# Eleven raw weight buffers and five split pairs instead of thirteen and four, in an encoder step on eight cores

## The chip, the cores and the metric

The kernel runs on all 8 cores of one Trainium2 chip. The cores compute different token windows with the same program and do not exchange data. The metric is the time of one execution in microseconds of device time, which is that of the slowest core. Smaller is better.

## The reference

One inference step of a small encoder with model width 1024: an mLSTM layer with a gated convolutional FFN, then shared keys and values, then a stick-breaking attention layer with a second FFN and a final norm. What matters here is the FFN, which runs twice with its own weights:

```python
def conv_ffn(x, g_norm, w_up, w_conv, b_conv, w_down, prev):
    T = x.shape[1]
    u = rmsnorm(x, g_norm) @ w_up
    a = u[..., :D_FF]
    val = u[..., D_FF:]
    ext = jnp.concatenate([prev.astype(a.dtype), a], axis=1)
    acc = b_conv
    for i in range(CONV_WIDTH):
        acc = acc + w_conv[i] * ext[:, i:i + T]
    h = jax.nn.gelu(acc.astype(jnp.float32)) * val.astype(jnp.float32)
    return h.astype(x.dtype) @ w_down, ext[:, -(CONV_WIDTH - 1):]
```

The up matrix is 1024 x 5632 and the down matrix 2816 x 1024, both in float32.

## The kernel before

Each core holds 128 tokens and streams every weight from HBM once. A **block** is 128 partitions x 1024 float32 (512 KB). There are 196 blocks in the run that is profiled, numbered in the order in which TensorE uses them: 32 of the first layer (`wk`, `wv`, `wq`, `wo`, `wout`, the last eight of which are called out 0 to 7 below), 66 of the first FFN, 8 + 8 + 8 + 8 of the keys, queries, values and output of the attention, and 66 of the second FFN. The FFN works in 11 groups g of 256 hidden columns. A group has four up blocks, up g.0 to up g.3, and two down blocks; the down blocks are used two groups late, so TensorE's order in a group is up g.0 to g.3, down 2(g-2), the transposition T(g) of the group's result, down 2(g-2)+1. In the block order the first FFN is followed directly by the key blocks `wka`.

**Two kinds of buffer.** A block lands in one of `NRAW` raw buffers (`wraw`), in turn, by block number modulo `NRAW`. Some blocks are used from there in float32: out, the keys, the queries, the values and the odd down blocks. The others, the up blocks and the even down blocks (5 of 6 in an FFN group; in the first layer `wk` and `wv` too), are **split**: ScalarE copies the block into a rounded high part (`whi`, line 1037), VectorE subtracts it from the raw block into a low part (`wlo`, line 1317), and TensorE uses both parts in three fast matmuls in place of a slow float32 one. The pairs of parts sit in `NSP` buffers, again in turn.

**Who frees what.** SyncE issues the loads strictly in block order. Block b waits for the buffer of block b - NRAW:

```python
                    b = FIRST[r] + o
                    if b - NRAW in SPLIT:
                        dma.wait_ge(w_split, SPLIT[b - NRAW] + 1)
                    elif b >= NRAW:
                        multiplied(dma, b - NRAW)
```

So a raw buffer is free when its block has been split (for a split block) or multiplied (for another). ScalarE's copy of split s waits for the block's landing, and for TensorE to be done with split s - NSP (`split_until`, lines 1029 to 1038).

**The order of the work around a split** is written out by hand. In the stage ahead of an FFN (the loop over out m, in the second half over the attention's output blocks) both engines split the first `NSP` blocks of the FFN, one after each output block. In the FFN, ScalarE's order in group g is

```python
                    split_until(min(ahead + NSP + 1, end))
                    ...  gel(g-1): the gelu of group g-1, line 1088
                    split_until(min(ahead + NSP + 3, end))
                    ...  tok(g): the copy of group g's result out of PSUM, line 1098
                        split_until(min(ahead + NSP + 4, end))
                    ...  hb(g-1): the rounding of the hidden rows, line 1105
```

where `ahead` is the number of splits that TensorE has used up when it begins group g. T(g) on TensorE (line 705) needs tok(g). VectorE's order (conv, `ahead + 5`, hidden, `ahead + 8`, low part of hidden) has its numbers written out and does not depend on `NSP`.

Of the kernel before, what the change touches and what calls it, by code (L numbers as in the profile page):

```python
# [70 lines left out]
OFF_VA = OFF_KA + H  # L71
OFF_QB, OFF_VB, OFF_OB, OFF_FFNB = 0, 8, 16, 24
NB = OFF_FFNB + len(FFN_BLOCKS)
NRAW, NSP = 13, 4
BANKS = 8
STAT_LAG = 2
NSQ, NSQ0 = 8, 3
# [1923 lines left out]
```

## Time and profile before

| what | us |
|---|---|
| median of 3 runs | 437.32 (436.86 to 437.38) |
| the profiled execution, whole | 439.3 |
| its span, slowest core (core 3) | 437.5 |
| its spans over all cores | 433.3 to 437.5 |
| TensorE busy, core 3 | 412.5 |
| ScalarE busy, VectorE busy | 231.7, 271.8 |
| HBM traffic of a core | 111.49 MB, mean 255 GB/s |

Times in rows are microseconds from the start of core 3's span. The first FFN runs from about 141 to 248, the second from about 320 to 427; the out loop before the first ends at about 141, the loop over the attention's output blocks before the second at about 320. The releaser in square brackets is what ended the idle time of the engine before a row.

### The profile page before, as it was taken

What the parts mean: (1) busy time and instruction counts of PE and PEld (TensorE: products, weight loads), DVE (VectorE), ACT (ScalarE), POOL (GpSimd) and SP (SyncE); (2) the same over time, 40 slices, a digit from 0 to 9 for tenths busy, and PEclk for the clock granted to TensorE, in tenths of its full rate; (3) what the DMA queues carried; (4) which work ended last, traced back from release to release, by engine and by line L of the source; (5) the groups of instructions that cost most, each with busy time, mean ns of one, the idle gap of its engine ahead of it and who ended that gap; (6) DMA issues with size and microseconds to landing.
All of it is one profiled execution on the core that took longest, in us unless ns stands there. A gap on an engine that the chain in (4) does not pass through costs nothing.

```text
span 437.5 us, 5937 instructions; the slowest of 8 cores (433.3 to 437.5 us)
## 1 busy us (share of the span) xinstructions
PE 412.5 (94%) x2147; PEld 327.1 (75%) x2147; DVE 271.8 (62%) x518; ACT 231.7 (53%) x382; POOL 13.1 (3%) x32
## 2 busy tenths in 40 slices
PE   3999999999999989999999899999999999999980
PEld 3776878899989767777766699767987677677750
DVE  4935656014366799999897211044748998999842
ACT  2925435030545876676774360054558767667731
POOL 3200010000000100000000000000000000000000
PEclk9999999999999999999999999999999999999996
DMA  7999457043668999999999999975899999999701
GB/s 189 305 311 305 147 133 241 14 131 121 194 190 260 264 315 335 336 305 337 342 328 309 335 322 347 283 266 191 228 233 290 337 314 335 323 342 313 267 7 53
DMA packets 32340, 111.49 MB, mean 255 GB/s; under 512 B 3848, under 2 KB 5144, under 8 KB 32304
## 3 DMA queue, kind: packets, MB, share of 16 engines
q1 hardware_dynamic: 30560, 105.98, 76.0%
q0 software_dynamic: 1600, 4.79, 3.8%
q8 instruction: 19, 0.31, 0.3%
q10 hardware_dynamic: 144, 0.26, 0.2%
q14 instruction: 17, 0.14, 0.1%
HBM read 109.14 MB, written 1.89 MB: 254 GB/s over the span
## 4 chain that ended last, share of the span: by engine, by line
PE 81%; DVE 6%; DMA 5%; ACT 4%; issue 2%; SPq 0%; ACTq 0%; DVEq 0%
PE banks L653 16%; PE banks L716 7%; PE banks L695 7%; PE banks L697 7%; PE banks L696 7%; PE banks L770 5%; PE banks L771 5%; PE banks L772 5%; DMA wraw<-in_down 3%; PE banks L678 3%; ACT whi L1037 2%; PE banks L718 2%; PE banks L705 2%; PE banks L720 2%; PE banks L719 2%
## 5 line engine op out<-in xcount | busy, mean ns | idle before, releaser
L1317 DVE TENSOR_TENSOR wlo<-wraw,whi 128x1024 fp32r<-128x1024 f32 x121 | 144.8, 1221 | 19.1 <-ACT whi L1037 15.8
L1037 ACT ACTIVATE whi<-wraw 128x1024 fp32r<-128x1024 f32 x121 | 126.5, 1052 | 42.0 <-PE banks L697 39.3
L695 PE MATMUL banks<-whi,xf 128*128 128x512 f32 x176 | 77.0, 438 | 0.4 <-DVE wlo L1317 0.4
L697 PE MATMUL banks<-whi,xf 128*128 128x512 f32 x176 | 69.8, 396 | 0.0
L696 PE MATMUL banks<-wlo,xf 128*128 128x512 f32 x176 | 69.8, 396 | 0.0
L770 PE MATMUL banks<-whi,xhl 128*128 128x512 f32 x96 | 39.8, 415 | 5.5 <-DVE wlo L1329 5.5
L695 PEld LDWEIGHTS banks<-whi,xf 128*128 128x128 f32 x176 | 33.2, 188 | 11.9 <-issue 5.1
L716 PE MATMUL banks<-wraw,hid 128*128 128x512 f32 x88 | 42.0, 593 | 0.0
L696 PEld LDWEIGHTS banks<-wlo,xf 128*128 128x128 f32 x176 | 33.2, 189 | 10.7 <-issue 3.8
L697 PEld LDWEIGHTS banks<-whi,xf 128*128 128x128 f32 x176 | 33.1, 188 | 8.1
L771 PE MATMUL banks<-wlo,xhl 128*128 128x512 f32 x96 | 39.0, 406 | 0.0
L772 PE MATMUL banks<-whi,xhl 128*128 128x512 f32 x96 | 38.8, 404 | 0.0
L653 PE MATMUL banks<-xn,wraw 128*128 128x128 f32 x256 | 29.2, 275 | 0.0
L653 PEld LDWEIGHTS banks<-xn,wraw 128*128 128x128 f32 x256 | 29.1, 192 | 0.1
L770 PEld LDWEIGHTS banks<-whi,xhl 128*128 128x128 f32 x96 | 18.7, 195 | 10.6 <-issue 6.0
L718 PE MATMUL banks<-whi,hb 128*128 128x512 f32 x44 | 20.2, 459 | 3.8 <-DVE hb L1415 2.5
L771 PEld LDWEIGHTS banks<-wlo,xhl 128*128 128x128 f32 x96 | 18.7, 195 | 4.6 <-issue 0.2
L772 PEld LDWEIGHTS banks<-whi,xhl 128*128 128x128 f32 x96 | 18.7, 195 | 4.6
L716 PEld LDWEIGHTS banks<-wraw,hid 128*128 128x128 f32 x88 | 15.2, 190 | 9.2 <-issue 8.6
L1088 ACT ACTIVATE gel<-acc,par 128x128 f32<-128x128 f32 x44 | 15.0, 388 | 12.5 <-DVE acc L1397 12.5
L1098 ACT ACTIVATE tok<-banks,rstd 128x512 f32<-128x512 f32 x22 | 15.0, 683 | 5.5 <-PE banks L697 5.5
L720 PE MATMUL banks<-whi,hb 128*128 128x512 f32 x44 | 17.6, 400 | 0.0
(225 smaller groups left out, 538.5 us busy)
## 6 DMA issues: line engine op xcount, KB each, us to landing
wraw<-in_up SPq DMA_DIRECT2D x88, 512.0 KB, 10.3
wraw<-in_down SPq DMA_DIRECT2D x44, 512.0 KB, 12.6
wraw<-in_wv SPq DMA_DIRECT2D x8, 512.0 KB, 21.4
wraw<-in_wo SPq DMA_DIRECT2D x8, 512.0 KB, 5.3
wraw<-in_wout SPq DMA_DIRECT2D x8, 512.0 KB, 4.7
wraw<-in_wka SPq DMA_DIRECT2D x8, 512.0 KB, 16.6
wraw<-in_wqb SPq DMA_DIRECT2D x8, 512.0 KB, 9.6
wraw<-in_wva SPq DMA_DIRECT2D x8, 512.0 KB, 8.5
```

The costliest lines, as they stand in the source:

```text
L653: ins = mm(out, wraw[:, b % NRAW, k * P:(k + 1) * P], src[:, k0 + k, :], start=(first and k == 0), stop=(last and k == n - 1))
L695: mm(out, xf[:, i, 0, :], hi, start=(i == 0), stop=False)
L696: mm(out, xf[:, i, 0, :], lo, start=False, stop=False)
L697: ins = mm(out, xf[:, i, 1, :], hi, start=False, stop=(i == KT - 1))
L716: return mm(y[c], hid[:, g % 3, 1, :], wraw[:, b % NRAW, cols], start=False, stop=(f == FT - 1))
L718: mm(y[c], hb[:, g % 3, 0, :], hi, start=first, stop=False)
L720: return mm(y[c], hb[:, g % 3, 1, :], hi, start=False, stop=False)
L770: mm(outs[t], xhl[:, k, 0, toks], hi, start=(k == 0), stop=False)
L771: mm(outs[t], xhl[:, k, 0, toks], lo, start=False, stop=False)
L772: ins = mm(outs[t], xhl[:, k, 1, toks], hi, start=False, stop=(k == KT - 1))
L1037: a(whi[:, s % NSP, :], wraw[:, c % NRAW, :], ACT.Copy).then_inc(w_high, 1)
L1317: v.tensor_tensor(wlo[:, s % NSP, :], wraw[:, c % NRAW, :], fb(whi[:, s % NSP, :]), ALU.subtract).then_inc(w_split, 1)
```

## The change

The 13 raw buffers become 11 and the 4 pairs of split buffers become 5. A raw buffer has 4 KB in each partition and a pair 8 KB, so the memory stays the same (52 + 32 KB against 44 + 40 KB).

```diff
-NRAW, NSP = 13, 4
+NRAW, NSP = 11, 5
```

No matmul, copy, subtraction or load is added or taken away. TensorE's, SyncE's and GpSimd's orders are unchanged; what changes for SyncE is the block that each load waits for. ScalarE's and VectorE's orders change in both FFNs, in the same way.

ScalarE in the out loop, where each output block's result is added (`xf` is the high part of the FFN's input, `sq` its square):

```order
 L1071 ACTIVATE xf<-x,par 128x128
 L1056 ACTIVATE sq<-x 128x128
+L1037 ACTIVATE whi<-wraw 128x1024
 L1071 ACTIVATE xf<-x,par 128x128
 L1056 ACTIVATE sq<-x 128x128
```

A fifth copy into `whi`, that of up 1.0, now stands in the out loop.

ScalarE in the last group (g = 10) of the FFN, with the gelu of group 9, the copy tok(10) and the rounding hb(9):

```order
 L1037 ACTIVATE whi<-wraw 128x1024 x2
 L1088 ACTIVATE gel<-acc,par 128x128 x2
-L1037 ACTIVATE whi<-wraw 128x1024 x2
+L1037 ACTIVATE whi<-wraw 128x1024
 L1098 ACTIVATE tok<-banks,rstd 128x512
 L1105 ACTIVATE hb<-hid 128x128
```

The pattern of copies between gel and tok is the same in the groups before, but each copy is of the split one further on, so that one copy fewer is left for the end: by tok(10) the last one, down 20, is done in both kernels, by tok(9) up 10.1 before and up 10.2 now.

VectorE at the beginning of the FFN, after the root of the norm and ahead of the first conv:

```order
 L1352 TENSOR_TENSOR rstd<-nr,rstd_t 128x1
-L1317 TENSOR_TENSOR wlo<-wraw,whi 128x1024 x4
+L1317 TENSOR_TENSOR wlo<-wraw,whi 128x1024 x3
 L1385 TENSOR_SCALAR acc<-banks,par 128x128 x2
 L1389 TENSOR_TENSOR acc<-acc,prev_taps 128x2x2
```

One of four subtractions has gone from here into the out loop; the rest of VectorE's order is the same.

## Rows read from the trace of the kernel before

**Rows 1.** The page: busy time by engine; DMA share in 40 slices.

```profile
PE 412.5 (94%) x2147; PEld 327.1 (75%) x2147; DVE 271.8 (62%) x518; ACT 231.7 (53%) x382; POOL 13.1 (3%) x32
...
DMA  7999457043668999999999999975899999999701
```

**Rows 2.** Windows: stretch, length, busy PE PEld DVE ACT POOL, clock, DMA share, GB/s.

```profile
126.00:141.00 15.00, 15.00 (x133) 15.00 (x134) 11.32 (x27) 7.05 (x17) 0.00 (x0) 1.00 0.74 207
...
150.00:238.00 88.00, 85.44 (x356) 62.73 (x355) 78.79 (x147) 61.43 (x87) 0.00 (x0) 1.00 1.00 328
...
320.00:410.00 90.00, 88.38 (x381) 65.93 (x379) 78.58 (x143) 64.88 (x91) 0.54 (x1) 1.00 0.99 314
```

**Rows 3.** Chain that ended last: start us, us, what.

```profile
138.87 1.89 PE banks L653 x16
...
172.74 1.72 PE banks L716 x4
181.92 1.72 PE banks L716 x4
...
221.55 14.32 DMA wraw<-in_down
...
236.86 0.68 ACT tok L1098
237.58 0.67 PE banks L705 x4
```

**Rows 4.** Timeline of SyncE's loads: start us, us, queue, line, what, count.

```profile
110.74 28.36 SPq L552 DMA_DIRECT2D wraw<-in_up  x12
140.79 1.60 SPq L552 DMA_DIRECT2D wraw<-in_down  x2
```

**Rows 5.** DMA issues, 130:141: count, KB each, median us to landing.

```profile
wraw<-in_up SPq DMA_DIRECT2D x5, 512.0 KB, 5.5
```

**Rows 6.** DMA issues, 200:222, same columns.

```profile
wraw<-in_up SPq DMA_DIRECT2D x8, 512.0 KB, 13.8
```

**Rows 7.** Timeline of PE, 130:172, rows with idle time before them.

```profile
153.33 0.47 PE L695 MATMUL banks<-whi,xf 128*128 128x512 f32 x1 [0.22 <-DVE wlo L1317]
...
155.30 0.66 PE L705 MATMUL banks<-ident,tok 128*128 128x128 f32 x4 [0.33 <-ACT tok L1098]
...
160.84 0.50 PE L718 MATMUL banks<-whi,hb 128*128 128x512 f32 x1 [0.67 <-DVE wlo L1317]
...
162.91 0.66 PE L705 MATMUL banks<-ident,tok 128*128 128x128 f32 x4 [0.40 <-ACT tok L1098]
```

**Rows 8.** Timeline of ACT at the end of the first FFN.

```profile
232.90 1.06 ACT L1037 ACTIVATE whi<-wraw 128x1024 fp32r<-128x1024 f32 x1 [0.15 <-DMA wraw<-in_down]
235.89 1.06 ACT L1037 ACTIVATE whi<-wraw 128x1024 fp32r<-128x1024 f32 x1 [1.93 <-DMA wraw<-in_down]
236.86 0.67 ACT L1098 ACTIVATE tok<-banks,rstd 128x512 f32<-128x512 f32 x1
```

**Rows 9.** Timeline of PE at the same place.

```profile
237.58 0.66 PE L705 MATMUL banks<-ident,tok 128*128 128x128 f32 x4 [0.95 <-ACT tok L1098]
```

**Rows 10.** The first key block's load: its issue, its time to landing.

```profile
223.19 0.33 SPq L552 DMA_DIRECT2D wraw<-in_wka  x1
...
wraw<-in_wka SPq DMA_DIRECT2D x1, 512.0 KB, 16.5
```

**Rows 11.** Second FFN, the load of down 16: issue, time to landing.

```profile
394.72 0.33 SPq L552 DMA_DIRECT2D wraw<-in_down  x1
...
wraw<-in_down SPq DMA_DIRECT2D x1, 512.0 KB, 12.9
```

**Rows 12.** Timeline of ACT in group 9 of the second FFN.

```profile
405.43 1.06 ACT L1037 ACTIVATE whi<-wraw 128x1024 fp32r<-128x1024 f32 x1 [0.21 <-PE banks L697]
406.84 0.69 ACT L1098 ACTIVATE tok<-banks,rstd 128x512 f32<-128x512 f32 x1 [0.35 <-PE banks L697]
```

**Rows 13.** Timeline of PE in group 9 of the second FFN.

```profile
407.99 0.60 PE L705 MATMUL banks<-ident,tok 128*128 128x128 f32 x4
```

**Rows 14.** Waits of the whole span: us in total, times, longest.

```profile
ACT whi L1037 <- PE banks L697: 39.3, 32, 2.2
```

## The prediction, made before the change was run

> **What bounds the kernel now.** I read the page first. TensorE is busy for 412.5 of 437.5 us [rows 1], so an edit of buffers can win back only its waits, and can lose whatever new waits it makes. The page's DMA line stands at 9 tenths over both FFNs. The windows make that exact: over 150:238 the 16 DMA engines are busy for a share of 1.00 and move 328 GB/s, over 320:410 0.99 and 314 GB/s, but over 126:141, the out loop ahead of the first FFN, 0.74 and 207 GB/s [rows 2]. So there are two regimes. In the out loop the queue waits for buffers; in the FFNs it waits for nothing and runs at its full rate. A block is 0.524 MB, so at 328 GB/s it takes 1.60 us. TensorE uses up one FFN group, six blocks, in 181.92 - 172.74 = 9.18 us [rows 3], 1.53 us a block. In an FFN the transfers are slightly slower than TensorE, and the FFN runs without a wait only because it begins with a reserve of landed blocks.
>
> The second thing to see is how far that reserve lasts. At the end of the first FFN ScalarE, which has to split down 18 and down 20 ahead of tok(10), stands idle 0.15 and 1.93 us for their landings [rows 8], and TensorE waits 0.95 us for tok(10) [rows 9]. The chain of waits runs through that load: it was issued at 221.55, landed 14.32 us later at 235.87, then tok(10) at 236.86 and T(10) at 237.58 [rows 3]. The reserve of the first FFN is thus just used up at its end. In the second FFN it isn't: there, ScalarE's copies and tok(9) wait for TensorE and for no DMA [rows 12].
>
> The third view is TensorE's idle rows at the beginning of an FFN: 0.22, 0.33, 0.67 and 0.40 us [rows 7], 1.62 us together, all behind the splits and copies with which ScalarE and VectorE catch up there. The second FFN has four waits of the same kind.
>
> **The change part by part.** *Two raw buffers fewer, in the out loop.* SyncE's issue of down 0 at 140.79 [rows 4] follows TensorE's end of out 7 at 138.87 + 1.89 = 140.76 [rows 3]: block 44 waited for block 31, 13 back. In this loop every load is released by one used block, and takes 5.5 us to land [rows 5]. With 11 buffers the load that goes out at 140.79 is block 42, and at that moment two blocks fewer have landed or are on their way. From there on the queue is full in either kernel, so all landings of the FFN shift by two places: each block lands when the block two places behind it landed before. That is the central step. The shift is about 2 x 1.60 = 3.2 us.
>
> *The fifth pair.* It lets up 1.0 be split in the out loop, one of the four subtractions that VectorE now does in a row at the FFN's beginning. This costs one more copy of 1.06 us [rows 8] (a copy of the same shape) and one subtraction in a loop in which ScalarE is busy 7.05 and VectorE 11.32 of 15 us [rows 2]; both fit into the idle time there, so nothing is charged. It removes work from the catch-up behind the four waits of rows 7, at most 2 x 1.62 = 3.2 us in all. Later in the FFNs ScalarE mostly waits for TensorE to give a pair free (39.3 us in 32 waits [rows 14]); a fifth pair shortens that wait, but nobody waits for the copies there, so it gains nothing. It also frees one raw buffer earlier. That doesn't help the landings: the loads go in order, and block 42 waits for out 7 however early the splits are done.
>
> *ScalarE's order.* Each copy is now of the split one further on. So by tok(g) ScalarE must have split up (g+1).2 rather than up (g+1).1: it asks for a landing one block sooner, with tok(g), on which T(g) and TensorE wait, queued behind it. Only tok(10) asks for the same block as before, down 20, the last split.
>
> *First FFN.* Down 20 landed at 235.87; two places behind it in the queue (down 20, down 21, first key block) stands the first key block, issued at 223.19 and landed 16.5 us later, at 239.7 [rows 10]. From the landing to T(10) it is 237.58 - 235.87 = 1.71 us (copy, tok, transposition). So T(10) comes at 241.4 in place of 237.58: **+3.8 us**. What follows T(10) is unchanged. The earlier groups meet the same lateness in smaller portions; they don't add to it, since T(10) is set by the landing. For the same reason the 1.62 us saved at this FFN's beginning are lost again: TensorE arrives sooner and waits longer.
>
> *Second FFN.* It also begins behind a buffer-bound loop, so its landings are also two places late. Here the sharpest demand is the new one, up 10.2 by tok(9). Two places behind up 10.2 stands down 16, issued at 394.72 and landed 12.9 us later, at 407.6 [rows 11]. With 1.71 us from there, T(9) comes at 409.3 in place of 407.99 [rows 13]: **+1.3 us**. The gain at the beginning is eaten here too.
>
> *The rest.* In the first layer and between the FFNs the DMA line has slices of 0 to 7 tenths [rows 1], and TensorE takes 1.89 us for a block of 16 records [rows 3], longer than a transfer; loads issued a little later cost nothing there.
>
> **The sum.** +3.8 + 1.3 = +5.1 us on the slowest core. The profiled execution took 439.3 us, 1.8 more than its span, and would go to 444.4; the median of the runs is 437.32, 2.0 below it, and I take the same difference from there: **442.4 us**. Bounds: with the mean rate in place of the two landings the first FFN loses 3.2 us, and if the reserve of the second just suffices it loses nothing: 440.5. If the second FFN loses two whole blocks as well, 3.8 + 3.2 gives 444.3.
>
> **Rivals.** *The transfers make up the two blocks.* Everything above hangs on the queue being at its limit at 1.60 us a block. If the transfers could go faster than 1.53 us a block when more is asked of them, the deficit would vanish within the first groups, and what is left is the gain at the beginnings: 437.32 - 3.2 = 434.1. For it: four waits of the same form, in both FFNs, that a further pair removes. Against it: a share of 1.00, and 13.8 us from issue to landing in the first FFN [rows 6] against 5.5 in the out loop [rows 5]; 13.8 us are more than eight blocks of queue, which faster transfers would have emptied. Chance 0.13.
> The Trainium skill gives this rival its strongest words: HBM Reference, Specifications (TRN2), puts the share of a core at about 358 GB/s when both cores of a domain stream. By that figure a block takes 1.46 us, an estimate from that page, less than TensorE's 1.53. The trace disagrees: 328 and 314 GB/s at a share of 1.00 and 0.99 [rows 2].
>
> *The reserve is one block less, not two.* 13 + 4 buffers are 17 and 11 + 5 are 16. If the earlier split lets the queue run ahead as far as the sum says, the first FFN loses 1.6 us, the second none, and its gain of 1.6 us stays: 437.3, no change. Against it: the order of the loads, as said. Chance 0.09.
>
> *The queue runs dry.* A late TensorE frees raw buffers late. An odd down block stays in its buffer until it is multiplied, and 11 places behind it the queue stands. If it emptied there for half a microsecond in each of 8 groups of both FFNs, the kernel would lose 8 us more: 450. It decides once fewer blocks are queued at that point than the 5.5 us of an unloaded landing [rows 5] cover, some four. The 13.8 us of rows 6, less two buffers of 1.60, leave 10.6. Chance 0.05.
>
> **How the numbers follow.** Forecast 0.73, rivals 0.13, 0.09 and 0.05. Within 0.2% (0.9 us, about what a measurement of this kernel can tell from no change) of 437.32 lies the second rival and a little of the first: same 0.10. Faster 0.13, slower 0.77. The forecast's own range is 440.5 to 444.3. To hold 8 times in 10 it is opened to 437.0, which takes in the second rival, and to 445.5 for a slower core than core 3.
>
> **What would show it.** Right: at the end of the first FFN ScalarE's copies wait for `wraw` from its fourth or fifth group on, and TensorE has a wait for tok in front of most T(g), 0.3 to 0.7 us each; T(10) some 4 us later relative to the FFN's beginning; the same in the last groups of the second FFN; the DMA share still 1.00 with the same rate; the four idle rows at the FFN's beginning smaller. Wrong: copies that wait for TensorE as before, landings of the first FFN that end less than 3 us after their old times, or a rate over 342 GB/s (0.524 MB in 1.53 us).

## The result, and the profile after

The changed kernel takes 440.83 us, the kernel before in the same series 437.07 (medians of 7). The ratio is 1.0076, 95% interval 1.0054 to 1.0097, or +3.3 us by the ratio: slower, as forecast, by less than the forecast +5.1. (The ratios, and the time with 10 raw buffers below, leave out executions in which some cores ran at a mean granted clock below 0.93 and the others at about 0.98; here these are two of the seven.) The profiled execution has a span of 439.1 us on core 3 (437.5 before).

The page of the kernel after: busy time, DMA share in 40 slices, the chain that ended last by engine, and the group of ScalarE's copies into `whi` (busy us and mean ns, then idle us before it with the releaser of most of it).

```profile
PE 412.7 (94%) x2147; PEld 326.8 (74%) x2147; DVE 273.1 (62%) x518; ACT 232.4 (53%) x382; POOL 13.1 (3%) x32
...
DMA  7999145054667998999999889986689999999901
...
PE 62%; DMA 17%; DVE 12%; ACT 5%; issue 2%; SPq 0%; ACTq 0%; DVEq 0%
...
L1037 ACT ACTIVATE whi<-wraw 128x1024 fp32r<-128x1024 f32 x121 | 126.6, 1053 | 55.1 <-DMA wraw<-in_up 28.4
```

TensorE's work is what it was [rows 1], the chain now runs 17% of the span through loads, and the copies stand idle behind them. The chain of the kernel before:

```profile
PE 81%; DVE 6%; DMA 5%; ACT 4%; issue 2%; SPq 0%; ACTq 0%; DVEq 0%
```

The waits of the whole span say for whom ScalarE's copies wait now (first three lines), and how long they waited for landings before (last two):

```profile
ACT whi L1037 <- DMA wraw<-in_up: 28.4, 24, 3.6
ACT whi L1037 <- PE banks L697: 17.0, 13, 3.5
ACT whi L1037 <- DMA wraw<-in_down: 9.1, 9, 2.4
```

```profile
ACT whi L1037 <- DMA wraw<-in_down: 2.1, 2, 1.9
ACT whi L1037 <- DMA wraw<-in_up: 0.7, 3, 0.3
```

Before, 39.3 us were for TensorE to give a pair free [rows 14] and 2.8 for landings; now 17.0 are for a pair and 37.5 for landings. The windows that answer to [rows 2]:

```profile
126.00:141.00 15.00, 14.96 (x129) 14.60 (x127) 11.01 (x24) 8.92 (x21) 0.68 (x2) 1.00 0.84 246
150.00:238.00 88.00, 82.94 (x337) 60.20 (x336) 76.10 (x137) 57.30 (x81) 0.00 (x0) 0.98 0.99 323
320.00:410.00 90.00, 88.56 (x395) 67.30 (x395) 77.38 (x143) 64.39 (x92) 0.53 (x1) 1.00 0.99 319
```

The queue is as full as before; in the first FFN TensorE has lost 2.5 us of busy time in 88. Its timeline on core 3 has the place, some of the rows with idle time before them, first and second FFN (the rows that answer to [rows 7], [rows 9] and [rows 13]; the row at 240.34 is T(10) of the first FFN, the one at 382.67 T(6) of the second):

```profile
157.89 0.50 PE L718 MATMUL banks<-whi,hb 128*128 128x512 f32 x1 [0.37 <-DVE wlo L1317]
163.60 0.72 PE L705 MATMUL banks<-ident,tok 128*128 128x128 f32 x4 [4.04 <-ACT tok L1098]
...
240.34 0.66 PE L705 MATMUL banks<-ident,tok 128*128 128x128 f32 x4 [0.29 <-ACT tok L1098]
...
342.97 0.50 PE L718 MATMUL banks<-whi,hb 128*128 128x512 f32 x1 [0.36 <-DVE wlo L1317]
345.04 0.66 PE L705 MATMUL banks<-ident,tok 128*128 128x128 f32 x4 [0.40 <-ACT tok L1098]
...
382.67 0.66 PE L705 MATMUL banks<-ident,tok 128*128 128x128 f32 x4 [0.69 <-ACT tok L1098]
```

Of the four idle rows at an FFN's beginning the first two are gone and the third has gone from 0.67 to 0.37 us; the fourth was 0.40, and in the first FFN it has become 4.04 us, at T(2). There is no wait at T(9) of the second FFN. ScalarE just ahead of T(2):

```profile
157.31 1.06 ACT L1037 ACTIVATE whi<-wraw 128x1024 fp32r<-128x1024 f32 x1 [3.57 <-DMA wraw<-in_up]
...
160.65 1.06 ACT L1037 ACTIVATE whi<-wraw 128x1024 fp32r<-128x1024 f32 x1 [1.69 <-DMA wraw<-in_up]
161.91 1.06 ACT L1037 ACTIVATE whi<-wraw 128x1024 fp32r<-128x1024 f32 x1 [0.21 <-DMA wraw<-in_up]
162.88 0.67 ACT L1098 ACTIVATE tok<-banks,rstd 128x512 f32<-128x512 f32 x1
```

The three copies are up 3.0, 3.1 and 3.2, each waiting for its landing; tok(2) stands behind the third, which the new order asks for. The chain runs through that block's load, and on into the matmuls of down 1:

```profile
144.78 17.11 DMA wraw<-in_up
...
163.60 0.72 PE banks L705 x4
164.32 3.35 PE banks L716 x4
```

Landed at 144.78 + 17.11 = 161.89, T(2) at 163.60: the 1.71 us that the prediction took from a landing to its T. Why these blocks come so late shows on GpSimd, which issues the loads of the attention's cache just before, and a store of 258 KB behind them; its timeline, and the DMA issues of 130:141 (KB, median us to landing):

```profile
140.32 0.53 POOL L1775 DMA_DIRECT2D kc<-in_cache_k  x1 [78.06 <-DVE x L1340]
140.84 0.53 POOL L1776 DMA_DIRECT2D vc<-in_cache_v  x1
```

```profile
kc<-in_cache_k POOLq DMA_DIRECT2D x1, 512.0 KB, 10.3
vc<-in_cache_v POOLq DMA_DIRECT2D x1, 512.0 KB, 13.9
```

The two loads land at about 150.6 and 154.7. Blocks 43 to 47, which land from 147.3 to 160.6, come 2.8 to 3.7 us apart, blocks 48 to 55 behind them 1.24 to 1.54 us. The kernel before has the same two loads and the store there; its T(2) asked for one block less, and block 48 landed 3.5 us sooner after the FFN's first matmul (mean of the cores).

**By stages.** The length of an FFN, from its first matmul to the first one behind it (in the second FFN to the end of its last), taken from each core's timeline:

| us | before, mean of 8 cores | after | before, core 3 | after, core 3 |
|---|---|---|---|---|
| first FFN | 107.46 | 109.59 | 107.41 | 112.02 |
| second FFN | 107.56 | 106.39 | 107.58 | 107.08 |

From the queries to the first FFN and between the FFNs every stage agrees within 0.1 us. So core 3 has lost 4.6 us in the first FFN and won 0.5 in the second; its span grew by only 1.6 us since the work ahead of the queries, which differs between executions, took 1.9 us less, and the tail 0.7 less. The mean core has lost 2.1 and won 1.2. T(2) waits from 0.8 to 4.0 us, according to the core, and the time is that of the slowest.

### The profile page after: what moved, and what is told of

It reads as the page before. It is cut to its first block, busy times and chain, and to the rows that moved or that the text cites. A ratio compares the mean times of both kernels' runs of the same rounds, so it can differ in the third digit from the quotient of the medians.

```text
span 439.1 us, 5936 instructions; the slowest of 8 cores (433.3 to 439.1 us)
## 1 busy us (share of the span) xinstructions
PE 412.7 (94%) x2147; PEld 326.8 (74%) x2147; DVE 273.1 (62%) x518; ACT 232.4 (53%) x382; POOL 13.1 (3%) x32
## 4 chain that ended last, share of the span: by engine, by line
PE 62%; DMA 17%; DVE 12%; ACT 5%; issue 2%; SPq 0%; ACTq 0%; DVEq 0%
PE banks L653 13%; DMA wraw<-in_up 12%; PE banks L770 5%; PE banks L771 5%; PE banks L772 5%; PE banks L716 5%; DVE wlo L1317 4%; PE banks L695 4%; PE banks L697 4%; PE banks L696 4%; PE banks L678 3%; DMA wraw<-in_down 3%; ACT whi L1037 2%; PE banks L885 2%; DMA xraw<-in_x_now 1%
## 5 line engine op out<-in xcount | busy, mean ns | idle before, releaser
L770 PE MATMUL banks<-whi,xhl 128*128 128x512 f32 x96 | 39.3, 410 | 4.9 <-DVE wlo L1329 4.9
L716 PE MATMUL banks<-wraw,hid 128*128 128x512 f32 x88 | 43.7, 613 | 0.0
L772 PE MATMUL banks<-whi,xhl 128*128 128x512 f32 x96 | 38.4, 400 | 0.0
L718 PE MATMUL banks<-whi,hb 128*128 128x512 f32 x44 | 20.2, 459 | 3.2 <-DVE hb L1415 2.5
L705 PE MATMUL banks<-ident,tok 128*128 128x128 f32 x88 | 13.6, 277 | 6.1 <-ACT tok L1098 6.1
L705 PEld LDWEIGHTS banks<-ident,tok 128*128 128x128 f32 x88 | 10.3, 140 | 11.1 <-ACT tok L1098 9.1
```

What stands on the lines that cost most here:

```text
L705: ins = tr(out[:, j * W:(j + 1) * W], tok[:, g % 2, j * P:(j + 1) * P], ident[:, :])
L716: return mm(y[c], hid[:, g % 3, 1, :], wraw[:, b % NRAW, cols], start=False, stop=(f == FT - 1))
L718: mm(y[c], hb[:, g % 3, 0, :], hi, start=first, stop=False)
L770: mm(outs[t], xhl[:, k, 0, toks], hi, start=(k == 0), stop=False)
L772: ins = mm(outs[t], xhl[:, k, 1, toks], hi, start=False, stop=(k == KT - 1))
```

## The experiments

**Which part does what.** Only the first number, on the kernel before:

```diff
-NRAW, NSP = 13, 4
+NRAW, NSP = 11, 4
```

> 11 raw buffers with the old 4 pairs: the raw half of the change by itself, with ScalarE's order as in the kernel before. Theory (two blocks fewer have landed at the FFN's beginning, and the landings set T(g)): the first FFN loses what it lost in the changed kernel, less the 1.6 us by which the fifth pair's order asks sooner in the early groups, and nothing is gained at the beginnings; last T(10) of the first FFN as late as in the changed kernel. Time 439 to 442, at least 2 us over the kernel before. Rival (it is ScalarE's order, the copy of up (g+1).2 ahead of tok(g), that costs): without the order no wait for tok in the first groups, 437 to 438.

440.41 us, ratio 1.0072 (1.0059 to 1.0086): the whole loss in time. (As means of the cores its FFNs took 109.28 and 107.73 us, so the mean core loses 2.0 us in all, against 0.9 in the changed kernel.) Here it comes where the prediction had put it, at T(9) and T(10) of the first FFN (PE's timeline on core 4, the slowest):

```profile
227.97 0.66 PE L705 MATMUL banks<-ident,tok 128*128 128x128 f32 x4 [1.02 <-ACT tok L1098]
239.03 0.66 PE L705 MATMUL banks<-ident,tok 128*128 128x128 f32 x4 [1.66 <-ACT tok L1098]
```

Next 11 and 5, but with ScalarE's order of before written out in numbers:

```diff
-                    split_until(min(ahead + NSP + 1, end))
+                    split_until(min(ahead + 5, end))
...
-                    split_until(min(ahead + NSP + 3, end))
+                    split_until(min(ahead + 7, end))
...
-                        split_until(min(ahead + NSP + 4, end))
+                        split_until(min(ahead + 8, end))
```

> 11 raw buffers and 5 pairs, but in the FFN ScalarE stops its copies where it did with 4 pairs (ahead + 5, + 7, + 8 written out), so that tok(g) waits for up (g+1).1 again; the fifth split in the loop ahead of the FFN stays. Theory: the landings are as late as in the changed kernel; T(2) waits for the landing of up 3.1 instead of up 3.2, 1.3 to 3.3 us sooner, but T(10) still waits for down 20, so the end of the first FFN moves by under 1.5 us: 438.5 to 440.5. Rival (the order alone costs): all of the loss goes and the gain at the beginnings stays, 434 to 436.5.

440.93 us, 1.0078 (1.0059 to 1.0098). It lies above the range that was expected. PE's timeline on core 7, the slowest, at the beginning and at T(10):

```profile
151.40 0.47 PE L695 MATMUL banks<-whi,xf 128*128 128x512 f32 x1 [0.22 <-DVE wlo L1317]
153.38 0.66 PE L705 MATMUL banks<-ident,tok 128*128 128x128 f32 x4 [0.34 <-ACT tok L1098]
...
238.64 0.66 PE L705 MATMUL banks<-ident,tok 128*128 128x128 f32 x4 [1.67 <-ACT tok L1098]
```

The first two waits of [rows 7] are both there. Up 1.0 is split in the out loop in this kernel too, so the split that was moved isn't what shortens the beginning; ScalarE's order is. The other way round, the new order on the kernel before (`ahead + 6`, `+ 8`, `+ 9` with 13 and 4):

> 13 raw buffers and 4 pairs, with ScalarE's copies in the FFN one split further on (ahead + 6, + 8, + 9): the order of the changed kernel without its buffers. The run with 5 pairs and the old order gained nothing at the FFNs' beginnings, so the 1.3 us that each beginning gains in the changed kernel hang on the order. If the order alone does it: beginnings of 24.4 in place of 25.75 us in the second FFN, landings as before, 435 to 436.5. If it needs the fifth pair: the copy ahead of gel and tok waits for TensorE to give a pair free, tok comes late in every group, 438 to 442.

446.42 us, 1.0200 (1.0185 to 1.0216): the second of the two cases, but slower than the 438 to 442 us given for it. On core 3 TensorE waits at nearly every T(g):

```profile
171.60 0.65 PE L705 MATMUL banks<-ident,tok 128*128 128x128 f32 x4 [0.38 <-ACT tok L1098]
181.38 0.66 PE L705 MATMUL banks<-ident,tok 128*128 128x128 f32 x4 [0.38 <-ACT tok L1098]
```

A group takes 9.78 us here (181.38 - 171.60) in place of 9.18 [rows 3]: the copy that now stands ahead of tok(g) waits for TensorE to give a pair free. ScalarE's timeline just ahead of the second of these waits:

```profile
179.69 1.06 ACT L1037 ACTIVATE whi<-wraw 128x1024 fp32r<-128x1024 f32 x1 [0.22 <-PE banks L697]
180.65 0.67 ACT L1098 ACTIVATE tok<-banks,rstd 128x512 f32<-128x512 f32 x1
```

So the order needs the fifth pair, and the pair needs the order; only together do they shorten a beginning: the first three groups of the second FFN take 24.43 us with both (the changed kernel), 25.75 before and with the pair alone, 26.46 with the order alone (means of the cores).

**The other loads.** If the loss is one of places in the queue, two more blocks in it should cost what two buffers cost. The kernel before with its cache loads issued twice, the second time into tiles that are written later (the engines' waits for these loads were raised to match; not shown):

```diff
+                pool.dma_start(kT[:, :, :], A["cache_k"][tile]).then_inc(cache_loaded, 16)
+                pool.dma_start(vv[:, :], A["cache_v"][tile]).then_inc(cache_loaded, 16)
```

> The kernel before, with two further loads of 512 KB each (the cache tiles again, into the buffers of the new keys and values that are written later) behind the cache loads at the beginning of the first FFN. Nothing of the buffers or the order changes. Theory: two blocks' worth of transfers in the queue at that place cost what two raw buffers fewer cost in the first FFN, 2 us on the mean core, up to 4 on the slowest: 439 to 441, all of it in the first FFN. Rival (what costs in the changed kernel is the buffers' turn or the order, not the queue): 437 to 437.8.

440.92 us, 1.0069 (1.0057 to 1.0082). The first FFN took 109.72 us as a mean of the cores (+2.3), the second 107.56 as before. T(10) of the first on core 3, where it had waited 0.95 us [rows 9]:

```profile
238.72 0.66 PE L705 MATMUL banks<-ident,tok 128*128 128x128 f32 x4 [1.72 <-ACT tok L1098]
```

Then the reverse: cache loads at the end of the first FFN, and the load of the final norm's weights (512 KB, which GpSimd issued at the second FFN's beginning) in its group 9, on either kernel (the two cache loads move with their wait, behind the stores of the layer's state):

```diff
-                copied(pool, USE[r, "out", KT - 1])
+                copied(pool, USE[r, "y", 0])
...
-                copied(pool, USE[r, "ob", KT - 1])
+                pool.wait_ge(rows_taken, 2 * FG * n + FG + 8)
```

> The changed kernel with two GpSimd loads moved: the cache tiles (2 x 512 KB) no longer at the beginning of the first FFN but at its end (after the first half of y is copied), the final gain (512 KB) no longer at the beginning of the second FFN but in its ninth group. Theory: two blocks' worth of transfers, 3.2 us, leave the queue just where the changed kernel is two blocks short, so the waits of TensorE for tok in the first FFN (2.1 us on the mean core, 4.6 on the slowest) go nearly all; 435 to 437.5. Rival (order, or waits other than landings): the waits for tok stay and the time is within 1 us of the changed kernel's 440.4.

> The kernel before with the same two loads moved. Theory: its reserve just lasted, with 0.95 us of waiting for tok(10) in the first FFN, so it wins about that: 435.5 to 436.8; the four waits at the beginning of each FFN stay at 1.6 us. Rival (reserve doesn't matter): 437.1 as before.

439.84 us, 1.0059 (1.0046 to 1.0073) on the changed kernel, 437.21, 0.9995 (0.9985 to 1.0006) on the one before: both missed. In the changed kernel the first FFN fell to 105.5 us as expected, but the last groups of the second rose from 26.7 to 29.6. On core 1:

```profile
406.09 0.66 PE L705 MATMUL banks<-ident,tok 128*128 128x128 f32 x4 [2.07 <-ACT tok L1098]
```

The one load in group 9 makes T(9) wait there; with 13 and 4 the same part of the FFN grew by 0.25 us as a mean. There the first FFN did fall, to 106.26 us, but the time hardly moved: on cores 3 and 4, the slowest, the second FFN took 0.9 and 1.1 us more. With 11 buffers there is nothing left at that place to pay for a block. So the load of the norm's weights was moved behind the last block's landing, with the cache loads as above:

```diff
-                pool.wait_ge(rows_taken, 2 * FG * n + FG + 8)
+                last = FIRST[r] + NB - 1
+                pool.wait_ge(w_loaded[last % NRAW], 16 * (last // NRAW + 1))
```

> The changed kernel with the cache tiles loaded at the end of the first FFN, as in the run with both loads late, and the final gain loaded after the last weight has landed, so that it meets no queue (in the run before, in the ninth group of the second FFN, it cost 2.9 us there). Theory (landed blocks at an FFN's beginning decide): first FFN 105.5 us on the mean core as in that run, second FFN 106.4 or less, so 3 us under the kernel before: 433.5 to 435.5. Rival (the loss of 11 buffers lies elsewhere): 438 to 440.

> The kernel before with the same two moves. Theory: its landings were in time nearly everywhere, so only the end of the first FFN gains, about 1 us on the mean core: 435.5 to 437. Rival (those loads cost something by themselves, whatever the reserve): as much gain as in the changed kernel, 433.5 to 435.

436.18 us, 0.9959 (0.9946 to 0.9973), with 11 and 5, and 436.87, 0.9974 (0.9965 to 0.9984), with 13 and 4: the first 0.7 us above the range expected of it, and still the fastest version here. On core 3 its T(2) waits 0.40 us in place of 4.04:

```profile
161.67 0.66 PE L705 MATMUL banks<-ident,tok 128*128 128x128 f32 x4 [0.40 <-ACT tok L1098]
```

Its FFNs took 105.36 and 106.46 us as means, against 106.27 and 107.55 with 13 and 4: 2.0 us less for the two together. The time differs by 0.7 us and the two intervals overlap: that 11 and 5 beat 13 and 4 once the loads are out of the way is what the stages say, while the time itself leaves it open.

**Further along the same way.** How the loss grows with the number of buffers, with and without the other loads:

```diff
-NRAW, NSP = 11, 5
+NRAW, NSP = 9, 6
```

> 9 raw buffers and 6 pairs: the same step taken twice. This asks whether the lateness of the landings is held through an FFN, as the prediction had it, or made up on the way. In the changed kernel the landings of the second FFN were 2.5 us late against before at block 152 and 0.5 us late at block 194. Theory (made up on the way, the more of it the fewer raw buffers): at the beginnings of the FFNs the landings are four places, some 6 to 7 us, later than before, the rate from block 144 to 194 is at or below the 1.57 us a block of the changed kernel, the first FFN takes 4 to 6 us more than before, the second 0 to 2 us more: 441 to 445 us. Rival (the lateness is held at 1.60 us for each place): first FFN +7 us, second +4.5 us, landings at the end as late as at the beginning, 447 to 450 us.

> 9 raw buffers and 6 pairs with the cache loads at the end of the first FFN and the norm weights' load behind the last weight, beside 11 and 5 with the same loads (436.2 us). Theory: the reserve of landed blocks is now the limit in both FFNs even without other loads in the queue, since it begins two blocks smaller again; the first FFN takes 1 to 4 us more than with 11 and 5: 437 to 441 us. Rival: with the other loads gone the transfers keep up with TensorE by themselves and the sixth pair takes part of what is left of the waits at the beginnings (0.37 and 0.40 us in each FFN): 435 to 436 us.

Ratio 1.0892 (1.0808 to 1.0975), which is 476.3 us, and 471.49 us, 1.0764 (1.0691 to 1.0838). Theories and rivals all missed, by 26 us and more. Core 4 of the first: the window 150:238, then one group on ScalarE, TensorE and SyncE.

```profile
150.00:238.00 88.00, 75.23 (x293) 53.53 (x292) 64.39 (x118) 52.06 (x71) 0.00 (x0) 0.94 0.85 286
```

```profile
200.79 1.06 ACT L1037 ACTIVATE whi<-wraw 128x1024 fp32r<-128x1024 f32 x1 [1.70 <-DMA wraw<-in_up]
203.53 1.06 ACT L1037 ACTIVATE whi<-wraw 128x1024 fp32r<-128x1024 f32 x1 [1.67 <-DMA wraw<-in_up]
204.49 0.67 ACT L1098 ACTIVATE tok<-banks,rstd 128x512 f32<-128x512 f32 x1
```

```profile
194.08 1.88 PE L716 MATMUL banks<-wraw,hid 128*128 128x512 f32 x4
...
205.21 0.66 PE L705 MATMUL banks<-ident,tok 128*128 128x128 f32 x4 [2.24 <-ACT tok L1098]
205.71 3.03 PE L716 MATMUL banks<-wraw,hid 128*128 128x512 f32 x4
```

```profile
195.99 2.12 SPq L552 DMA_DIRECT2D wraw<-in_up  x2
```

The DMA share is 0.85: here the queue does run dry, and the rows show a loop. TensorE ends down 5 at 194.08 + 1.88 = 195.96 and gives its buffer free; only then can SyncE issue block 66, nine places on (195.99). It lands, block 67 behind it lands, ScalarE copies both, then come tok and T (205.21), and only behind T is down 7 multiplied (until 208.74), which releases the next load. This round takes 208.74 - 195.96 = 12.78 us where a group should take 9.18. Call the odd down block behind T(g) block D. By tok(g+1) ScalarE needs block D + 8 with four pairs, D + 9 with five, D + 10 with six. Two more kernels were run to see whether the loss has its edge where the loop closes (the changed kernel with `10, 5` and with `9, 5`):

> The changed kernel with 10 raw buffers, 5 pairs. With 9 and 6 the trace showed a loop: the load of block D + 9 waits until TensorE has multiplied the odd down block D behind T(g), and T(g + 1) waits, by way of ScalarE's copies and tok(g + 1), for the landing of block D + 10, which queues behind that load. With 11 and 5, T(g + 1) asks for block D + 9, which block D - 2 gives free. With 10 and 5 it asks for D + 9, given free by D - 1, an even down block that is freed by its split, so the loop is still open. Theory (the step is steep only where the loop closes): one more place of lateness, 0.5 to 3.5 us more than the changed kernel, 441 to 444.5 us, no landing after landing more than 3 us apart in each group. Rival (each raw buffer costs more than the one before, with no such edge): half way to the 480 us of 9 and 6, 450 to 465 us.

> The changed kernel with 9 raw buffers, 5 pairs. T(g + 1) asks for block D + 9, whose load itself waits for the odd down block D: the loop is closed, one place less tightly than with 9 and 6. Theory (the loop): the queue stops once in each group, as with 9 and 6, TensorE waits about 2 us or more for tok in nearly every group; 455 to 475 us, a step of 10 us or more from 10 and 5. Rival (the sixth pair, that is ScalarE asking a block further ahead, made the loss of 9 and 6, and buffers alone cost 1 to 3 us each): 442 to 449 us.

| raw, pairs | T(g+1) needs | given free by | ratio | landings over 3 us apart, first FFN, per core |
|---|---|---|---|---|
| 13, 4 | D + 8 | D - 5 | 1 | 0.4 |
| 11, 5 | D + 9 | D - 2 | 1.0076 | 0.5 |
| 10, 5 | D + 9 | D - 1 | 1.017 | 0.3 |
| 9, 5 | D + 9 | D | 1.0458 | 2.1 |
| 9, 6 | D + 10 | D + 1, behind D | 1.0892 | 6.4 |

(10 and 5: one execution, 444.56 us against 437.27, so without an interval; its last column is of cores 0, 1 and 4 to 7 of the profile. 9 and 5: 457.3 us, interval 1.0435 to 1.0482. The last column counts the differences of successive landings of blocks 46 to 96. With 9 and 6 the load of D + 10 also stands behind that of D + 9, which waits for D.) 10 and 5 came out at the upper end of the theory's range, 9 and 5 inside its range with the step of over 10 us. But with 9 and 5 the queue stops two times in the first FFN, not once in each group, and TensorE's waits from T(3) on are 0.1 to 0.7 us as means of the cores, not 2 (T(1) and T(2) wait 2.5 and 1.3): at that point the loop only begins to bind. The sixth pair, with the same nine raw buffers, then costs another 19 us; how much of it is TensorE's lower clock (0.94 in the window above) is not shown. So what bites is how far ahead T(g) asks in relation to what holds the buffer, and not the number of buffers alone.

## Why the prediction was right or wrong

**The direction and its reason: right.** Two raw buffers fewer make the landings late, the reserve with which an FFN begins pays for it, and the first FFN has none to spare. At the beginning the shift has the forecast size: block 48 landed 17.87 us after the FFN's first matmul before and 21.41 after (mean of the cores), +3.5 where 3.2 was forecast; block 50, two places behind it, had landed at 21.46 before. Block 42 went out at 138.89, when out 7 was done, as said. That two more loads cost the first FFN about what two buffers fewer cost it (before_cache_twice, +2.3 and +2.1 us) confirms it from the other side.

**First FFN, +3.8: the size held on core 3, the place did not.** T(10) came 240.34 - 138.91 = 101.43 us after the FFN's first matmul, before 237.58 - 140.74 = 96.84: +4.6. But the prediction let the earlier groups meet the lateness "in smaller portions", with T(10) setting the end. In fact T(2) paid 4.04 us, in the third group, since the new order asks for up 3.2 there, while the cache loads are in the queue; T(10) then waited only 0.29 us. raw11_alone, with the old order, shows the predicted place. So the +4.6 us are made of other parts than the +3.8: 3.6 us more at T(2), 1.7 behind it at a lower clock (last section), 0.65 at T(5) and T(9), less 0.85 in the idle rows before T(2) and 0.66 at T(10). That the sums lie close is luck. And it is core 3's number: the mean core lost 2.1.

**The fifth pair: the place right, the cause wrong.** The beginnings did become shorter: in the second FFN by 1.3 us (25.75 to 24.43), and its four idle rows shrank from 1.62 to 0.76 us on core 3. The prediction gave that to the subtraction moved into the out loop; pair5_old_order has that move and none of the gain.

**Second FFN, +1.3, with the gain at its beginning "eaten here too": the step that failed.** It won 0.5 us on core 3 and 1.2 as a mean. The step held that each block of an FFN lands when the block two places behind it did before. For up 10.2 that meant 407.6 - 319.64 = 87.96 us after the FFN's first matmul; it was 408.40 - 322.41 = 85.99, and T(9) had no wait. As a mean of the cores the second FFN's landings were 2.5 us late at block 152, 0.8 at block 188 and 0.5 at block 194. The transfers made it up: from block 144 to 194 a block took 1.572 us, before 1.616. So the gain of 1.3 us at the beginning stayed, all but 0.1. The forecast of +5.1 for core 3 stands against 4.6 - 0.5 = 4.1 in the trace, and +3.3 in the ratio. Why the transfers were faster here stays open, and two buffers fewer are not enough for it: in raw11_alone and pair5_old_order the landings were 1.9 and 3.2 us late at block 152 and still 1.7 and 2.8 at block 194, much as the step had it; and in before_cache_twice, whose second FFN has the buffers, order and loads of the kernel before, a block took 1.589 us.

**The rivals.** *The transfers make up the two blocks* is true for most of the second FFN of the changed kernel. In the first the mean lateness fell too, from 3.5 us at block 48 to 2.0 at block 96, but T(2) asks before anything could be made up. The argument against this rival, that a share of 1.00 means a queue at its limit, falls: at such a share the windows of these runs show from 314 to 421 GB/s (last section). *One block less, not two* falls with the +3.5 us, though for the mean core its outcome (first FFN +1.6, second -1.6) lies nearer to the measured +2.1 and -1.2 than the forecast's +3.8 and +1.3. *The queue runs dry* did not happen with 11 and 5; it is what happens with 9, by the mechanism that the prediction gave for it, the odd down block that stays in its buffer.

**The signs.** Copies that wait for landings: right. A wait of 0.3 to 0.7 us at most T(g): wrong, one of 4 us and a few of 0.3 to 0.7 on core 3. T(10) some 4 us late: right on core 3 (4.6), 2.2 as a mean. The same in the second FFN: wrong. The DMA share unchanged: right. The idle rows smaller: right for three of four. Of the signs of being wrong one came half true: the landings of the first FFN ended (block 96) 2.0 us late as a mean and 4.6 on core 3, counted from its first matmul, where less than 3 was to speak against the forecast; the rate stayed below 342 GB/s in both windows (323 and 319).

## What to carry to other kernels

Look-ahead in an engine's order is paid from the reserve of landed data: before letting a hand-written order ask one block further, ask for the earliest place in the program at which that block is due, and what else is in the queue there. A DMA share of 1.00 does not say that the transfers cannot go faster, so a forecast should allow for a shift of the landings that shrinks on its way through a stage, down to nothing at its end. For a ring of buffers write down which block frees the one that the next step needs. While that block is done before the step, a place costs little (from D - 5 to D - 2 it was 3.3 us for all three, the next about 4, by one execution); once it is one that TensorE uses only behind the step itself, each further place costs much (13 and 19 us).

## What the runs showed of the hardware that was not expected

**A wait costs more than its length.** The granted clock of core 3 around T(2) of the changed kernel, window by window (the last three columns: clock, DMA share, GB/s):

```profile
160.00:164.00 4.00, 0.40 (x4) 0.40 (x5) 3.00 (x3) 3.14 (x4) 0.00 (x0) 1.00 1.01 355
164.00:166.00 2.00, 2.00 (x6) 0.97 (x5) 1.47 (x7) 1.64 (x3) 0.00 (x0) 0.51 1.01 356
166.00:168.00 2.00, 2.00 (x6) 0.90 (x5) 1.97 (x5) 0.00 (x0) 0.00 (x0) 0.63 0.99 334
168.00:170.00 2.00, 2.00 (x10) 1.64 (x9) 1.28 (x2) 0.84 (x1) 0.00 (x0) 1.00 0.63 211
```

After 4.04 us without a matmul TensorE worked at 0.51, about the lower of its two levels (1.2 in place of 2.4 GHz), and was back at 1.00 by 168. The four matmuls of down 1 behind T(2), on core 3 before and after:

```profile
163.40 1.88 PE L716 MATMUL banks<-wraw,hid 128*128 128x512 f32 x4
```

```profile
164.12 3.55 PE L716 MATMUL banks<-wraw,hid 128*128 128x512 f32 x4
```

That is 1.7 us on top of the wait. Not every wait has this price: in the same profile core 6 waited 2.32 us for tok(2) and took 2.94 us for down 1, core 5 waited 2.49 us and took 1.88, its clock still at 1.00; cores 0 and 2 waited 3.35 and 3.78 us and took 3.62. So a wait of this size was priced too low by the prediction, which let it cost its length.

**A DMA share of 1.00 does not fix the rate.** Over the FFNs of the changed kernel a core moves 319 to 323 GB/s at a share of 0.99, and from 160 to 166, in the rows above, 355 at a share of 1.01. With 9 raw buffers and 6 pairs, where the queues run dry at times, single stretches go higher; core 5, in its second FFN:

```profile
372.00:376.00 4.00, 3.92 (x20) 2.94 (x19) 3.85 (x5) 3.36 (x4) 0.00 (x0) 1.00 1.03 421
```

The spacing of two landings is no measure of this rate. From block 48 on, landings in the changed kernel lie 1.25 us apart, which by itself would be 419 GB/s, while the engines move 355: part of these blocks had been moved before. Over many blocks the spacing does tell the rate: from block 144 to 194 it was 1.57 to 1.60 us in the three kernels with 11 buffers and GpSimd's loads in their old places, 1.62 in the kernel before and 1.59 in before_cache_twice, with 13 buffers both. The Trainium skill (HBM Reference, Specifications (TRN2)) says that the two cores of a domain share its bandwidth, about 358 GB/s each when both stream, and that a core alone reaches about 425. The 421 GB/s lie near the second figure; the mean of 314 to 328 GB/s [rows 2] stays below the first. No run here shows what the neighbouring core did at the same moment, so why the mean differs from kernel to kernel stays open.
